# A hybrid RetNet/HGRN2 layer on eight cores: the first value unit's past tiles computed beside the first forget unit, the gate's product spread, single waits taken out

## The chip, the cores and the metric

The kernel runs on all 8 NeuronCores of one Trainium2 chip. Each core runs the same program on its own copy of the inputs and writes 128 of the 1024 output rows; nothing is exchanged between cores. The metric is the device time in microseconds of the slowest core.

## The reference, cut to what matters

```python
mod = silu(c) @ w_ada + b_ada                       # 2048 x 6144
shift, scale, gate = jnp.split(mod, 3, axis=-1)
h = layernorm(x) * (1 + scale) + shift              # 1024 x 2048
rq, rk, rv, rg, hq, hf, hi, hg = jnp.split(h @ w_in, SPLIT_POINTS, axis=-1)
ret = rmsnorm(retention(rotary(rq), rotary(rk), rv)) * silu(rg)      # 4 heads, 128 / 256
hgo = rmsnorm(hgrn2(hq, hf, hi, lb)) * hg_norm_w * silu(hg)          # 8 heads, 128 / 128
y = concat([ret, hgo]) @ w_out
out = layernorm(alpha * x + gate * y) * ln_w + ln_b
```

HGRN2 is a gated linear recurrence: the state of a head is decayed by a forget factor made from `hf`, and takes in the outer product of a key (also made from `hf`) and a value `hi`. All data is float32. Every large product is made of three products of split numbers (high x high, high x low, low x high).

## The kernel before

**Rows.** A core's own 128 rows are the last of its 8 row tiles; the 7 tiles ahead of it are "past" rows, needed for the recurrent states alone. `h` lies transposed in SBUF as 16 k-tiles (`h_hi`, `h_lo`), 1024 rows wide.

**Start.** The x tiles are normalized and turned. Then w_ada's shift and scale columns (33.5 MB) are streamed in 32 chunks of 1 MB (`ada_in`, four buffers, two DMAs each). Four chunks make one block j of 8. VectorE multiplies each of a chunk's four k-slices by its column of silu(c) and adds (`ada_add`, L1384), TensorE sums the result over the partitions (`mod_sums(j)`, 8 products with one moving column), VectorE adds the bias (`mod_columns(j)`), ScalarE then modulates k-tiles 2j and 2j+1 and rounds them to `h_hi`, and VectorE makes `h_lo` (`low_h(j)`). VectorE's order in a block is: two chunks, `mod_columns(j-1)`, one weight split, two chunks, `low_h(j-1)`.

**Units.** After that the work is a list of units (`UNIT`) of 8 steps. A step takes k-tiles 2kp and 2kp+1 of a 256 column weight slice of 256 KB. An "all" step makes the product for all 8 row tiles in the four banks of `main`: 24 matmuls with 512 moving columns in a forget unit (`hf`), 48 with 256 in a value or key unit (`hi`, `rk`). An "own" step is for the own tile alone: 6 matmuls with 256 columns in the bank `own`. The order is hf0 (all), hq0 (own), hi0 (all; own hg0), hf1 (all; own hq1), hi1, ..., hf3, hi3, rk0, rk1, then the last gate units, the retention part `G`, and the output product over w_out (64 steps of 3 matmuls with 512 columns). hf0 runs inside the start: `all_step(0, kp)` needs `h_ready` of k-tile 2kp+1, and the TensorE program has `mod_sums(kp+2)` behind it.

**Weights.** A ring of 8 slots (`w_raw`) is filled by SyncE's DMA queue in program order, each load waiting until its slot's last user is done; ScalarE makes `w_high` (L1019) and VectorE `w_low` (L1415). The ada loads are in the same queue. The eight first ring loads stand between the ada chunks 0 to 3 and 4 to 7.

**Chains beside the units.** The head pair n: ScalarE's exps, logs and keys (`forget_exps`, `forget_logs`, `forget_keys`), VectorE's scans (`running_decay`), GpSimd's `decay_keys`, TensorE's turns (`kturn`), then scores, state, output and mix. Pair 0 has its exps during hq0, logs to turns during hi0, scores to mix during hf1. The gate columns of w_ada (64 loads) are multiplied by VectorE (`gate_add`), one with each all step from hi0 to rk1.

**Retention and end.** In `G` the keys are multiplied with x tiles (four slots `x_raw`, centred by GpSimd), the result is modulated, split and multiplied with the value weights. Ten output weights are loaded ahead of the output product. `lnw_bc` and `lnb_bc` are loaded by GpSimd's queue three quarters through it.

Of the kernel before, what the change touches and what calls it, by code (L numbers as in the profile page):

```python
# [18 lines left out]
ACT = mybir.ActivationFunctionType  # L19
# [6 lines left out]
P = 128  # L26
# [13 lines left out]
W = 256  # L40
STEPS = 8
RING = 8
OUT_RING = 24
ABUFS = 4
SMALLS_AFTER = 5
XSLOTS = 4
E_SLOTS = 10
# [9 lines left out]
UNIT.append(("hi", 0, C_HI, C_HG))  # L57
# [16 lines left out]
ALSO = {UNIT_NO["rk", _q]: C_RG + W * _q for _q in range(RET_HEADS // 2)}  # L74

OWN_AT = {}
for _u, (_kind, _i, _, _own) in enumerate(UNIT):
    if _own is not None:
        OWN_AT[{"rk": "rq", "hf": "hq", "hi": "hg"}.get(_kind, _kind), _i] = "own", _u
    if _u in ALSO:  # L80
        OWN_AT["rg", _i] = "also", _u
# [3 lines left out]
SECOND_HALF = (("rg", 0), ("rg", 1), ("rg", RET_HEADS - 1))  # L85


GATE_UNIT, GATE_BLOCKS = UNIT_NO["hi", 0], D // 512
GATE_STEPS = NK * GATE_BLOCKS


RING_STEPS, GATE_AT = [], {}
for _u, (_kind, _i, _all, _own) in enumerate(UNIT):
# [6 lines left out]
    for _kp in range(STEPS):  # L100
        if _all is not None:
            RING_STEPS.append(("all", _u, _kp))
        if _own is not None:
            RING_STEPS.append(("own", _u, _kp))
        if _u in ALSO:
            RING_STEPS.append(("also", _u, _kp))
        if _u >= GATE_UNIT and _all is not None and len(GATE_AT) < GATE_STEPS:
            GATE_AT[_u, _kp] = len(GATE_AT)
            RING_STEPS.append(("gate", 0, GATE_AT[_u, _kp]))
assert len(GATE_AT) == GATE_STEPS  # L110

# [3 lines left out]
GATE_SUM_AT = {at: n // NK for at, n in GATE_AT.items() if n % NK == NK - 1}  # L115
K_ORDER = list(range(NK // 2, NK)) + list(range(NK // 2))
OUT_ORDER = [(k, nb) for k in K_ORDER[:-4] for nb in range(4)] + [(k, nb) for nb in range(4) for k in K_ORDER[-4:]]
# [8 lines left out]
START_SPLITS = STEPS + 2  # L126
START_LOADS = 4
# [51 lines left out]
for _step in ([step for step in RING_STEPS if step not in _rg2] + _rg2[:STEPS // 2] + LATE_OWN[:XE_SLOTS]  # L179
              + _rg2[STEPS // 2:] + LATE_OWN[XE_SLOTS:] + [("out", 0, j) for j in range(len(OUT_ORDER))]):  # L180
    _kind, _u, _n = _step
    if _kind != "gate":
        _ends_bank = _kind == "out" and OUT_ORDER[_n][0] == K_ORDER[-1] or _kind in ("all", "own", "also") and _n == STEPS - 1
# [25 lines left out]
RET_MIX_AT = tuple(12 + 7 * r for r in range(RET_HEADS))  # L209
# [4 lines left out]
for _n in range(HG_HEADS // 2):  # L214
# [46 lines left out]
def hymba_layer(nc, x, c, positions, core_tab, w_ada, b_ada, w_in, lb_logits, hg_norm_w, w_out, ln_w, ln_b, out):  # L261
# [21 lines left out]
    HOWN, KW, XS, XE, EX = 0, 8 * KB, 22 * KB, 36 * KB, 44 * KB  # L283
# [12 lines left out]
    ew_high, k_at = place("ew_high", EX, [P, E_SLOTS, 512], F32R)  # L296
    ew_low, _ = place("ew_low", H_LO + EX, [P, E_SLOTS, 512], F32R)
    ew_raw, _ = place("ew_raw", H_LO + EX, [P, E_SLOTS, 512])
# [7 lines left out]
    xw_high, k_at = place("xw_high", x_at, [P, 3, 512], F32R)  # L306
    xw_low, _ = place("xw_low", H_LO + x_at, [P, 3, 512], F32R)
    xw_raw, _ = place("xw_raw", H_LO + x_at, [P, 3, 512])
# [38 lines left out]
    x_mean = stats[:, 0:2 * NT].rearrange("p (t two) -> p t two", two=2)[:, :, 0]  # L347
    x_rstd_all = stats[:, 0:2 * NT].rearrange("p (t two) -> p t two", two=2)[:, :, 1]
# [19 lines left out]
    k_dec, _ = place("k_dec", at, [P, 2, PRE])  # L368
# [23 lines left out]
    sin_t, at = place("sin_t", at, [P, NT, 64])  # L392
    gt_shift, r_at = place("gt_shift", V_AT, [P, 2 * W])
# [41 lines left out]
    ada_used = sem("ada_used")  # L435
# [9 lines left out]
    own_done, own_read = sem("own_done"), sem("own_read")  # L445
    filled = {bank: sem(f"{bank}_filled") for bank in ("sc0", "sc1", "aux")}
# [16 lines left out]
    mhi_ready, mlo_ready, diag_ready = sem("mhi_ready"), sem("mlo_ready"), sem("diag_ready")  # L463
    late_in, norm_in = sem("late_in"), sem("norm_in")
# [28 lines left out]
    def slot_of(slot, ring, extra, x_extra, k_extra, xe):  # L493
        if slot < RING:
            return ring[:, slot, :]
        if slot >= OUT_RING:
            return xe[:, slot - OUT_RING, :]
        if slot < RING + E_SLOTS:
            return extra[:, slot - RING, :]
        slot -= RING + E_SLOTS  # L500
        return x_extra[:, slot, :] if slot < 3 else k_extra[:, slot - 3, :]
# [9 lines left out]
    def raw_of(step):  # L511
        if step[0] == "x":
            return x_raw[:, step[2] % XSLOTS, :]
        return slot_of(ring_slot(step)[0], w_raw, ew_raw, xw_raw, kx_raw, xe_raw)

    def low_of(step):
        if step[0] == "x":
            return x_low[:, step[2] % XSLOTS, :]
        return slot_of(ring_slot(step)[0], w_low, ew_low, xw_low, kx_low, xe_low)

    def high_of(step):
        if step[0] == "x":
            return x_high[:, step[2] % XSLOTS, :]
        return slot_of(ring_slot(step)[0], w_high, ew_high, xw_high, kx_high, xe_high)
# [19 lines left out]
    def _(sp):  # L544
        def ada(i):

            if i >= ABUFS:
                sp.wait_ge(ada_used, 4 * (i - ABUFS + 1))
# [6 lines left out]
        def ring_load(step):  # L555
# [7 lines left out]
            elif kind == "out" and n < E_SLOTS:  # L563
                last_k_step(sp, STEPS - 1)
                hown_copied(sp)
                sp.wait_ge(own_done, OWN_NO[OWN_NAME["own", LAST_OWN]])
            elif kind == "out" and n < OUT_RING and slot >= RING:
                sp.wait_ge(gt_done, NK)
            elif kind == "out" or i >= RING:
# [14 lines left out]
                elif b_kind == "all":  # L584
                    sp.wait_ge(bank_done[3], ALL_NO[b_u])
                elif b_kind in ("own", "also"):
# [3 lines left out]
            if kind in ("all", "own", "also"):  # L590
                col = ALSO[u] if kind == "also" else UNIT[u][2 if kind == "all" else 3]
# [30 lines left out]
        for i in range(4, 8):  # L622
            ada(i)
        issued = RING
        for j in range(2, NK // 2):
            for i in range(4 * j, 4 * j + 4):
                ada(i)
            if j >= START_LOADS:

                ring_load(RING_STEPS[issued])  # L630
                issued += 1
        for step in RING_STEPS[issued:]:
# [1374 lines left out]
```

## Time and profile before

| what | value |
|---|---|
| median of 3 runs | 940.6 us (938.52 to 946.75) |
| profiled execution, its own time | 939.16 us |
| its span (slowest core, 7) | 937.4 us |
| spans of the eight cores | 920.8 to 937.4 us |
| granted TensorE clock, mean per core | 0.920 to 0.942 |
| TensorE busy | 839.3 us (90%) |
| VectorE / ScalarE / GpSimd busy | 556.2 / 379.7 / 159.8 us |

The own time is 1.8 us longer than the span, and 1.4 us below the median. Times inside the profile are counted from the span's start. The profile gives each instruction's start and duration; matmuls overlap, so the distance of their starts, not their duration, is what each costs. In a timeline a row with a count merges that many equal instructions, and the bracket at its end is the engine's idle time ahead of it with what ended it.

### The profile page before, as it was taken

The page shows a single profiled execution, that of the slowest core. Times are in us where ns is not written, and L with a number is a line of the kernel's source. Part 1 is how long each engine was busy: PE and PEld are TensorE (multiplying, and loading weights), DVE is VectorE, ACT ScalarE, POOL GpSimd, SP SyncE. Part 2 cuts the span into 40 slices and gives each one's busy share as a digit, 9 for nine tenths or more (in the row PEclk, how much of TensorE's full clock was granted, in tenths as well). Part 3 has the DMA queues.
Part 4 walks back from the last instruction along what each step waited for, and adds up shares of the span by engine and source line. Part 5 has one row for each costly group of instructions (what it writes and reads, how often), then busy time and mean ns, then how long its engine had stood idle before and what let it go on. Part 6 is the DMA issues. An engine that isn't in the chain of part 4 may idle for free.

```text
span 937.4 us, 13453 instructions; the slowest of 8 cores (920.8 to 937.4 us)
## 1 busy us (share of the span) xinstructions
PE 839.3 (90%) x5297; PEld 765.0 (82%) x5297; DVE 556.2 (59%) x922; ACT 379.7 (41%) x619; POOL 159.8 (17%) x186
## 2 busy tenths in 40 slices
PE   2616767999999999999999999999999999999994
PEld 2515655899888998889988999999999788788882
DVE  5969889437443273433743256454728656774778
ACT  2613424563123622246322363224425545442762
POOL 0000000004100050000600005071501622210241
PEclk9866777899999999999999999999999988999887
DMA  9999998254334333334333433445348354542892
GB/s 272 305 263 296 274 290 262 61 143 112 92 111 129 109 113 112 97 117 122 116 102 101 124 114 109 118 136 146 102 138 238 93 182 137 160 137 73 242 316 116
DMA packets 126959, 147.17 MB, mean 157 GB/s; under 512 B 7832, under 2 KB 104432, under 8 KB 125488
## 3 DMA queue, kind: packets, MB, share of 16 engines
q1 hardware_dynamic: 125664, 142.80, 52.3%
q0 software_dynamic: 512, 3.41, 0.9%
q8 instruction: 42, 0.69, 0.3%
q10 hardware_dynamic: 720, 0.10, 0.1%
q14 instruction: 21, 0.17, 0.1%
HBM read 145.23 MB, written 1.05 MB: 156 GB/s over the span
## 4 chain that ended last, share of the span: by engine, by line
PE 72%; DMA 12%; DVE 9%; SPq 2%; DVEq 2%; issue 1%; ACT 1%; ACTq 0%
PE main L664 50%; PE own L664 11%; DMA ada_in<-w_ada 7%; PE sc L664 6%; PE aux L664 3%; DMA w_raw<-w_in 3%; DVE ada_sum L1384 2%; SPq L552 2%; DMA w_raw<-w_out 2%; DMA x_in<-x 1%; DVE stats L1390 1%; DVE w_low L1415 1%; DVEq L1387 1%; ACT w_high L1019 1%; PE sc L848 0%
## 5 line engine op out<-in xcount | busy, mean ns | idle before, releaser
L1415 DVE TENSOR_TENSOR w_low<-w_raw,w_high 128x512 fp32r<-128x512 f32 x232 | 170.2, 758 | 215.5 <-ACT w_high L1019 214.7
L1019 ACT ACTIVATE w_high<-w_raw 128x512 fp32r<-128x512 f32 x238 | 146.3, 628 | 272.4 <-DMA w_raw<-w_in 267.8
L664 PE MATMUL main<-w_high,h_hi 128*128 128x256 f32 x768 | 221.8, 289 | 0.0
L664 PE MATMUL main<-w_high,h_lo 128*128 128x256 f32 x768 | 220.0, 286 | 0.0
L664 PE MATMUL main<-w_low,h_hi 128*128 128x256 f32 x768 | 220.0, 286 | 0.0
L664 PEld LDWEIGHTS main<-w_low,h_hi 128*128 128x128 f32 x768 | 151.0, 197 | 0.0
L664 PEld LDWEIGHTS main<-w_high,h_hi 128*128 128x128 f32 x768 | 150.9, 196 | 0.0
L664 PEld LDWEIGHTS main<-w_high,h_lo 128*128 128x128 f32 x768 | 150.9, 196 | 0.0
L664 PE MATMUL main<-h_hi,w_high 128*128 128x512 f32 x256 | 107.7, 421 | 0.6 <-DVE v_buf L1473 0.6
L664 PE MATMUL main<-h_lo,w_high 128*128 128x512 f32 x256 | 104.6, 408 | 0.0
L664 PE MATMUL main<-h_hi,w_low 128*128 128x512 f32 x256 | 104.0, 406 | 0.0
L1918 POOL COPY k_own<-g_k 128x128 f32<-128x128 f32 x8 | 4.4, 547 | 499.0 <-DVE g_s L1614 499.0
L1384 DVE SCALAR_TENSOR_TENSOR ada_sum<-ada_in,vecs,ada_sum 128x512 f32<-128x512 f32 x112 | 76.5, 746 | 12.0 <-DMA ada_in<-w_ada 11.9
L664 PE MATMUL sc<-ones,ada_sum 128*128 128x1 f32 x128 | 28.1, 350 | 48.6 <-DVE ada_sum L1384 48.6
L664 PEld LDWEIGHTS sc<-ones,ada_sum 128*128 128x128 f32 x128 | 27.4, 325 | 51.4 <-DVE ada_sum L1384 51.4
L664 PEld LDWEIGHTS main<-h_hi,w_high 128*128 128x128 f32 x256 | 51.7, 202 | 10.9 <-issue 0.8
L664 PEld LDWEIGHTS main<-h_hi,w_low 128*128 128x128 f32 x256 | 51.0, 199 | 11.7
L664 PEld LDWEIGHTS main<-h_lo,w_high 128*128 128x128 f32 x256 | 51.6, 202 | 10.0
L664 PE MATMUL own<-w_high,h_hi 128*128 128x256 f32 x192 | 54.9, 286 | 0.9 <-DVE w_low L1415 0.9
L664 PE MATMUL own<-w_low,h_hi 128*128 128x256 f32 x192 | 54.9, 286 | 0.0
L664 PE MATMUL own<-w_high,h_lo 128*128 128x256 f32 x192 | 54.9, 286 | 0.0
L1027 ACT ACTIVATE lnx_t<-lnx_t,vecs 128x1024 f32<-128x1024 f32 x16 | 19.8, 1236 | 79.2 <-DVE vecs L1427 79.2
(304 smaller groups left out, 1538.9 us busy)
## 6 DMA issues: line engine op xcount, KB each, us to landing
w_raw<-w_in SPq DMA_DIRECT2D x216, 256.0 KB, 3.6
ada_in<-w_ada SPq DMA_DIRECT2D x64, 512.0 KB, 9.7
w_raw<-w_ada SPq DMA_DIRECT2D x64, 256.0 KB, 2.9
x_in<-x SPq DMA_DIRECT2D x8, 1024.0 KB, 18.4
ew_raw<-w_out SPq DMA_DIRECT2D x30, 256.0 KB, 8.9
x_raw<-x SPq DMA_DIRECT2D x16, 448.0 KB, 4.0
w_raw<-w_out SPq DMA_DIRECT2D x22, 256.0 KB, 8.8
xw_raw<-w_out SPq DMA_DIRECT2D x6, 256.0 KB, 8.0
```

What stands on the lines that cost most here:

```text
L552: sp.dma_start(ada_in[i % ABUFS][:, :, 256 * h:256 * h + 256], cols[:, :, h, 256 * j:256 * j + 256]).then_inc(ada_loaded[i % ABUFS], 16)
L664: return nc.tensor.matmul(*a, skip_group_check=True, **k)
L1019: fn(high_of(step), raw_of(step), ACT.Copy).then_inc(w_hi_ready, 1)
L1027: fn(lnx_t[:, k, :], lnx_t[:, k, :], ACT.Identity, bias=shift_t[:, k:k + 1], scale=scale1_t[:, k:k + 1])
L1384: stt(out=acc, in0=w, scalar=c_k, in1=acc, op0=ALU.mult, op1=ALU.add).then_inc(ada_used, 1)
L1387: dve.drain()
L1390: nc.vector.bn_stats(stats[:, 32 + 6 * j:38 + 6 * j], x_in[t][:, j * 512:(j + 1) * 512])
L1415: tt(low_of(step), raw_of(step), high_of(step).bitcast(F32), ALU.subtract).then_inc(w_lo_ready["dve"], 1)
L1918: nc.gpsimd.tensor_copy(k_own[:, cc * P:(cc + 1) * P], g_k[:, cc, OWN])
```

## The change

- The unit hi0 (all; own hg0) becomes hv0, an own unit for the own tile of the value columns. Its 7 past tiles are computed by new "early" steps in the banks `own`, `sc0`, `sc1` and the first half of `aux`, one beside each all step of hf0, in two halves (tiles 0 to 3, tiles 4 to 6) with `mod_sums(kp+1)` between them. `mod_sums` moves to the second half of `aux`. VectorE copies the four banks (`read_early`).
- In the first 8 ada chunks TensorE takes one of the four k-slices itself (`mod_product`, 4 matmuls with one column).
- VectorE's order in a block becomes: one chunk, `mod_columns(j-1)`, then twice (one chunk, one split, one `low_h`), one chunk. `low_h` and TensorE's wait go by single k-tiles. The ring loads of the start go two behind each block.
- hg0 becomes a third slice ("also") of hf1. The chain of pair 0 is spread over hq0, hv0, hf1 and hi1. The gate's products run from hf1 to rk0, two in eight of the steps.
- In the retention part: single waits of a head instead of a pair, the last two own products in `main`'s bank 0, head 2's weighting and one x tile's centring and `gate_diagonal` on ScalarE, three x slots instead of four. Twelve output weights ahead instead of ten, an output ring of 25, and the `lnw_bc`, `lnb_bc` loads at the end of SyncE's queue.

```diff
-XSLOTS = 4
-E_SLOTS = 10
+XSLOTS = 3
+E_SLOTS = 12
...
-UNIT.append(("hi", 0, C_HI, C_HG))
+UNIT.append(("hv", 0, None, C_HI))
...
+ALSO[UNIT_NO["hf", 1]] = C_HG
...
+        if _u == 0:
+            RING_STEPS.append(("early", 0, _kp))
...
-GATE_UNIT, GATE_BLOCKS = UNIT_NO["hi", 0], D // 512
+GATE_UNIT, GATE_BLOCKS = UNIT_NO["hf", 1], D // 512
+GATE_TWICE = [(UNIT_NO["hi", 1], _kp) for _kp in range(6)] + [(UNIT_NO["hf", 2], _kp) for _kp in (2, 3)]
...
+for _u, _step, _jobs in (
+        (0, 1, ("qturn",)), (0, 3, ("kturn0", "kturn1")), (0, 4, ("kturn2", "kturn3")),
+        (0, 5, ("scores0",)), (0, 6, ("scores1", "hg_state")), (0, 7, ("hg_o",)), (1, 4, ("mix",))):
...
-        for i in range(4):
-            ada(i)
-        sp.dma_start(masks[:], masks_dram).then_inc(tables_in, 16)
-        for step in RING_STEPS[:RING]:
-            ring_load(step)
...
+        for j in range(NK // 2):
             for i in range(4 * j, 4 * j + 4):
                 ada(i)
+            if j == 0:
+                sp.dma_start(masks[:], masks_dram).then_inc(tables_in, 16)
+            for step in RING_STEPS[2 * j:2 * j + 2]:
+                ring_load(step)
...
+        def early_step(kp, banks):
+
+            step = ("early", 0, kp)
+            slot, _ = ring_slot(step)
+            wait_lo(pe, step)
+            for b in banks:
+                bank = (own, sc0, sc1, aux)[b]
+                if b == 0 and kp == 0:
+                    pe.wait_ge(smalls_placed, 1)
+                elif b == 3:
+                    pe.wait_ge(mod_ready, min(kp + 2, NK // 2))
...
+        all_step(0, 0)
+        mod_product(6)
+        early_step(0, (0,))
+        mod_product(7)
+        early_step(0, (1,))
+        mod_sums(1)
+        early_step(0, (2, 3))
+        for kp in range(1, STEPS - 1):
+            all_step(0, kp)
+            early_step(kp, (0, 1))
+            mod_sums(kp + 1)
+            early_step(kp, (2, 3))
+        all_step(0, STEPS - 1)
+        early_step(STEPS - 1, (0, 1, 2, 3))
...
-                if u == 0 and kp < STEPS - 2:
-                    mod_sums(kp + 2)
...
         for j in range(1, NK // 2):
-            for i in range(4 * j, 4 * j + 4):
-                ada_add(i)
-                if i == 4 * j + 1:
-                    mod_columns(j - 1)
-                    split_lo(RING_STEPS[0:2] if j == 1 else RING_STEPS[j:j + 1])
-            low_h(j - 1)
+            ada_add(4 * j)
+            mod_columns(j - 1)
+            for part in (1, 2):
+                ada_add(4 * j + part)
+                split_lo(RING_STEPS[2 * j - 3 + part:2 * j - 2 + part])
+                low_h(2 * j - 3 + part)
+            ada_add(4 * j + 3)
...
+        def read_early():
+            for b, bank in enumerate((own, sc0, sc1, aux)):
+                tiles = 2 if b < 3 else 1
+                dve.wait_ge(early_done, b + 1)
+                nc.vector.tensor_copy(v_buf[:, 2 * b:2 * b + tiles, :],
+                                      bank[:, 0:tiles * W].rearrange("p (t n) -> p t n", t=tiles)).then_inc(early_read, 1)
...
-                if j == 3 * len(OUT_ORDER) // 4 - 1:
-                    pool.wait_ge(gt_done, NK)
-                    pool.dma_start(lnw_bc[:], ln_w.to_broadcast([P, D])).then_inc(norm_in, 16)
-                    pool.dma_start(lnb_bc[:], ln_b.to_broadcast([P, D])).then_inc(norm_in, 16)
```

## Rows read from the trace of the kernel before

**Rows 1.** Stretches: TensorE, its loads, VectorE, ScalarE, GpSimd busy, clock, DMA share, GB/s
```profile
140.00:160.00 20.00, 16.86 (x60) 13.71 (x59) 17.75 (x30) 6.53 (x7) 0.00 (x0) 0.73 0.97 294
20.00:34.00 14.00, 7.26 (x57) 6.15 (x56) 13.41 (x21) 9.23 (x22) 0.00 (x0) 1.00 1.00 322
890.00:900.00 10.00, 10.00 (x41) 8.26 (x41) 8.89 (x16) 8.68 (x19) 5.03 (x4) 0.81 1.04 353
```

**Rows 2.** TensorE's waits from 50 to 185 us: total, times, longest
```profile
PE sc L664 <- DVE ada_sum L1384: 48.6, 8, 14.9
```

**Rows 3.** Timeline of TensorE in the start: start, duration, instruction
```profile
57.16 3.57 PE L664 MATMUL sc<-ones,ada_sum 128*128 128x1 f32 x16 [10.17 <-DVE ada_sum L1384]
75.62 3.57 PE L664 MATMUL sc<-ones,ada_sum 128*128 128x1 f32 x16 [14.89 <-DVE ada_sum L1384]
79.05 0.77 PE L664 MATMUL main<-h_hi,w_high 128*128 128x512 f32 x1
79.63 0.63 PE L664 MATMUL main<-h_lo,w_high 128*128 128x512 f32 x1
80.05 0.63 PE L664 MATMUL main<-h_hi,w_low 128*128 128x512 f32 x1
...
89.67 3.57 PE L664 MATMUL sc<-ones,ada_sum 128*128 128x1 f32 x16 [3.33 <-DVE ada_sum L1384]
...
164.51 3.57 PE L664 MATMUL sc<-ones,ada_sum 128*128 128x1 f32 x16 [3.62 <-DVE ada_sum L1384]
```

**Rows 4.** Timeline of VectorE and ScalarE in the start
```profile
61.38 0.88 DVE L1380 TENSOR_SCALAR ada_sum<-ada_in,vecs 128x512 f32<-128x512 f32 x2 [4.28 <-DMA ada_in<-w_ada]
...
82.59 0.15 DVE L1427 SCALAR_TENSOR_TENSOR vecs<-sc,smalls_t 128x2 f32<-128x2 f32 x1
82.66 0.68 DVE L1415 TENSOR_TENSOR w_low<-w_raw,w_high 128x512 fp32r<-128x512 f32 x1
...
82.77 1.24 ACT L1027 ACTIVATE lnx_t<-lnx_t,vecs 128x1024 f32<-128x1024 f32 x1 [9.40 <-DVE vecs L1427]
...
83.25 2.73 DVE L1384 SCALAR_TENSOR_TENSOR ada_sum<-ada_in,vecs,ada_sum 128x512 f32<-128x512 f32 x4
...
84.09 1.06 ACT L1029 ACTIVATE h_hi<-lnx_t 128x1024 fp32r<-128x1024 f32 x1
...
89.54 2.35 DVE L1433 TENSOR_TENSOR h_lo<-lnx_t,h_hi 128x1024 fp32r<-128x1024 f32 x2
```

**Rows 5.** The chain that ended last, 188 to 276 us: start, duration, work
```profile
188.00 5.76 PE main L664 x48
...
243.04 5.71 PE main L664 x24
...
269.92 5.48 PE main L664 x24
```

**Rows 6.** First and last of ScalarE's nine steps from logs to keys, pair 0
```profile
200.00 2.01 ACT L1175 ACTIVATE g_s<-g_s,ones 128x2048 f32<-128x2048 f32 x1
...
209.86 2.15 ACT L1195 ACTIVATE g_s<-g_s,vecs 128x896 f32<-128x896 f32 x2
```

**Rows 7.** Scans on VectorE, then first and last of six steps on GpSimd
```profile
214.75 3.93 DVE L1614 TENSOR_TENSOR_SCAN g_s<-g_s,ones 128x896 f32<-128x896 f32 x2
...
218.75 0.34 POOL L1918 COPY k_own<-g_k 128x128 f32<-128x128 f32 x1 [217.43 <-DVE g_s L1614]
...
223.17 2.12 POOL L1920 TENSOR_TENSOR k_dec<-g_k,g_s 128x895 f32<-128x895 f32 x1
```

**Rows 8.** Loads to landing: the ring's (count, KB, median us), the x tiles'
```profile
w_raw<-w_in SPq DMA_DIRECT2D x216, 256.0 KB, 3.6
...
DMA to landing us min/median/max: 3.7/4.0/8.8
```

**Rows 9.** First and last of TensorE's ten waits from 185 us on
```profile
PE main L664 <- DVE w_low L1415: 1.7, 2, 0.9
...
PE sc L664 <- DVE kw_lo L1519: 0.5, 1, 0.5
```

More of the change, by code:

```diff
@@ L182 @@
     if _kind != "gate":
-        _ends_bank = _kind == "out" and OUT_ORDER[_n][0] == K_ORDER[-1] or _kind in ("all", "own", "also") and _n == STEPS - 1
+        _ends_bank = (_kind == "out" and OUT_ORDER[_n][0] == K_ORDER[-1]
+                      or _kind in ("all", "early", "own", "also") and _n == STEPS - 1)
         USED_NO[_step] = None if _ends_bank or _kind in ("wa", "wb") else 1 + sum(v is not None for v in USED_NO.values())
@@ L748, in own_step @@
                     rows = hown_part[hp][:, k, :] if u > LAST_K else h_part[hp][:, k, OWN]
-                    last = mm(own[:, cols], rows, (high_of, low_of)[wp](step)[:, kk * W:(kk + 1) * W],
+                    last = mm(main[:, 0, cols] if u > LAST_K else own[:, cols], rows, (high_of, low_of)[wp](step)[:, kk * W:(kk + 1) * W],
                               start=(k == 0 and i == 0 and name not in SECOND_HALF), stop=(k == NK - 1 and i == 2))
@@ L781, in times_values @@
                 for i, (hp, wp) in enumerate(PARTS):
-                    mm(main[:, 2 + q, :], hown_part[hp][:, k, :], w_part[wp][:, slots[q], :],
-                       start=(k == 0 and i == 0), stop=(k == NK - 1 and i == 2))
+                    last = mm(main[:, 2 + q, :], hown_part[hp][:, k, :], w_part[wp][:, slots[q], :],
+                              start=(k == 0 and i == 0), stop=(k == NK - 1 and i == 2))
+            if k == NK - 1:
+                last.then_inc(values_done, 1)
+            if k == 0:
+                pe.wait_ge(own_read, OWN_NO["rg", RET_HEADS - 1])
             pe.wait_ge(gt_ready, k + 1)
@@ L1022, in _ @@
         for j in range(NK // 2):
-            for step in RING_STEPS[0:2] if j == 0 else RING_STEPS[j + 1:j + 2]:
+            for step in RING_STEPS[2 * j:2 * j + 2]:
                 w_hi(step)
@@ L1165, in forget_exps @@
                 wait_filled(act, "scores1", n - 1)
-            for b in range(4):
+            for b in banks:
                 cc, hs = b // 2, slice(b % 2 * 512, (b % 2 + 1) * 512)
@@ L1758, in _ @@
                 continue
+            steps = SPLITS_AT[u, n]
             if u and n == 0:
+                if UNIT[u - 1][0] == "hi":
+                    i = UNIT[u - 1][1]
+                    wait_filled(dve, "kturn3", i)
+                    read_banks(u - 1, v_buf)
+                    split_lo(SPLITS_AT[u - 1, STEPS - 1][-1:])
                 chains(u, n)
-            split_lo(SPLITS_AT[u, n])
+            if UNIT[u][0] == "hi" and n == STEPS - 1:
+                steps = steps[:-1]
             if AT_STEP[n_at - 1] in GATE_SUM_AT:
+                split_lo(steps)
                 gate_columns(GATE_SUM_AT[AT_STEP[n_at - 1]])
-            if (u, n) in GATE_AT:
-                gate_add(GATE_AT[u, n])
+                for gate in GATE_AT.get((u, n), ()):
+                    gate_add(gate)
+            else:
+                for gate in GATE_AT.get((u, n), ()):
+                    gate_add(gate)
+                split_lo(steps)
             if u and n:
```

357 lines of the change are left out of this document (251 added, 106 removed).

## The prediction

> **What bounds the kernel now.** I read the page's forty slices first, for where TensorE isn't full: in the start alone. Then its waits, split at 185 us: 48.6 us in eight waits ahead of that point, all for VectorE's ada sums [rows 2], and ten waits of 0.5 to 1.7 us behind it [rows 9], together 10.2 us. So behind 185 us the kernel is bound by TensorE's own work, and ahead of it by the ada stream. The stretch of 140 to 160 us shows how: DMA share 0.97 at 294 GB/s, VectorE busy 17.75 of 20, TensorE 16.86 but at a granted clock of 0.73 [rows 1]. The timeline says what the clock is. After a wait of 3.33 us the sums run their 16 records in 3.57 us, and after such a row the matmuls with 512 columns start 0.42 us apart (80.05 less 79.63) [rows 3]: the 1.2 GHz level. In steady work 24 of them take 5.48 us, 0.228 us each, and 48 with 256 columns 5.76 us, 0.120 us each [rows 5]: the 2.4 GHz level. Six such waits and clock drops, one in each block of about 15 us (75.6 us for the second sums, 164.5 for the eighth, 14.8 us a block [rows 3]), are what can be filled.
>
> **Past tiles moved into the start.** hi0's 48 matmuls a step become 42 early ones and 6 own ones of hv0. The count of matmuls is the same; where they run differs. At 2.4 GHz an early step is 42 x 0.120 = 5.04 us [rows 5]. All steps, early steps and sums of one block are 5.48 + 5.04 + about 2.0 (16 records at half of 3.57, plus start [rows 3]) = 12.5 us, which fits the 14.8 us block. What matters is the chain inside a block, since `mod_sums(kp+1)` now stands behind all step kp and half an early step, where `mod_sums(kp+2)` stood behind all step kp.
>
> I follow it from the end c of `mod_columns(j)`. VectorE: one chunk 4 x 0.67 = 2.7, one split 0.6, one `low_h` 1.15 [rows 4] = c+4.4; ScalarE's 1.24 + 1.06 [rows 4] lies beneath. TensorE's first k-tile starts at c+4.5 and takes 2.75. VectorE's next chunk, split and `low_h` end at c+8.9, so the second k-tile runs c+9.0 to c+11.7. Half an early step (24 x 0.120) ends at c+14.6, the sums at c+16.6, the columns at c+16.9. VectorE itself needs 14.7 a block, DMA 4.19 MB of ada and 0.52 MB of weights at 294 GB/s, 16.0 us [rows 1]. The period is thus 16.9 us, set by this chain, longer than the 14.8 of now. TensorE is idle in it from 2.2 us behind the sums to c+4.5 (2.5 us) and between the k-tiles (1.7 us). Whether the clock falls in such gaps no row says outright: from 20 to 34 us TensorE was busy 7.26 of 14 us, in idle pieces of 2.1 us, at a granted clock of 1.00, while gaps of 3.33 us and more ended at 1.2 GHz [rows 1, 3]. I take a drop in one block of four, 2.5 to 3 us each: **17.6 us a block**. Bounds: 16.0 (DMA alone) and 20 (a drop in each).
>
> **The first blocks.** The first sums start at 57.16 [rows 3]; four slices fewer on VectorE (4 x 0.67) put them at 54.5, their end at 58. Chunk 4 now has 2 ring loads ahead of it, not 8: 1.5 MB less at 294 GB/s is 5.3 us, so it lands at 56.1, not 61.4 [rows 4], and its three slices are done at 58.1. Columns at 58.4. Chunk 5 lands 3.6 us behind chunk 4; with 2.0 of slices, 0.6 and 1.15 the first k-tile starts at 63.5, where all step 0 started at 79.05 [rows 3]. At 1.2 GHz it takes 5.1, the second about 4, then two TensorE products (8 records each, about 1 us), 2.9 us of early work and the sums: the second sums end at **79**, as now (79.2). What is gained by the early start goes into the early step. The products on TensorE themselves cost 8 x 1 us, beside waits.
>
> **End of the start.** Eighth sums: 79 + 6 x 17.6 = 184.6 (now 168.1 [rows 3]). Behind them: columns 0.3, ScalarE 4.7 for two k-tiles, `low_h` 1.2, second k-tile 2.75, early step 5.04, and semaphores: 14.4. The past tiles are done at **199**.
>
> **hq0 and hv0.** The sixteen own steps are 11.5 us of matmuls at 0.72 (an eighth of 5.76 [rows 5]), but each takes a load of 256 KB, 0.9 us at 294 GB/s, and the ring holds 8. hv0's loads start as hq0's slots come free, and land 3.6 us later [rows 8]. ScalarE has 0.62 for each of some 12 splits there, and pair 0's two logs and an exp of 2 us each [rows 6] in the same queue: hv0's last splits wait behind them. I get 14.3 us: hf1 starts at **213.3**. Bounds: 11.5 (nothing late) and 18 (ScalarE's 13.4 us of work in a row behind the last exps of `forget_exps`). `read_early`'s four copies are hidden beside the last early step's banks, except the last (0.7), which hq0 doesn't need.
>
> **hf1.** It takes hg0 as a third slice (8 x 0.72 = 5.8), and pair 0's turns (28 + 2 of them, 3.2 us), which lay in hi0 before. Its chain must now fit: keys end on ScalarE at about hf1+12 (12 us from logs to keys before, of which the logs are now ahead [rows 6]), scans and sums of logs 4.7, GpSimd 6.5 (218.75 to 225.29) [rows 7]: hf1+24 to 25. The first turns stand behind step 3, at hf1+27. Cover 2 to 3 us; if it is gone, TensorE waits for the excess once. VectorE stands in `level_args` for the same signal, with step 4's splits behind it: I take 1 us. So hf1's start of 213.3 compares with 213.3 + 5.8 + 3.2 + 1 = 223.3 against 243.0 now [rows 5]: **19.7 us less**.
>
> **The small parts.** The ten waits behind 185 us hold 10.2 us [rows 9]. Single heads' waits, `main`'s bank 0 for the late own products, `gate_diagonal` on ScalarE and the spread gate products each aim at one of 0.5 to 1.7 us; what comes next is the same splits. I take 3.5 us, of 0 to 7. The third x slot gone is a cost: an x tile is now loaded one product (8 us) before ScalarE reads it; 4.0 landing and 1.7 centring leave 2.4 us, and the longest landing of 8.8 [rows 8] would eat them once or twice: 0 to 5 us, taken as nothing, since the median landing of 4.0 is the nearest to most of the 13 tiles. Two more output weights ahead and the `lnw_bc`, `lnb_bc` loads behind all of them take 2 MB out of the way of the last weights; but SyncE's queue issues them when its last weight's slot is free, and TensorE works there without a gap at a clock of 0.81 [rows 1], so this is worth at most the w_low wait of 1.7 us, already counted [rows 9].
>
> **Sum.** 19.7 + 3.5 = 23.2 us off the profiled execution's own 939.2: 916. The median of the runs stands 1.4 higher: **917**.
>
> **The rivals.**
> - *The chain in a block is shorter than I make it* (VectorE's order leaves the second k-tile earlier, the DMA is the bound): 16.0 to 16.5 a block, 1.1 to 1.6 less, times six, 7 to 10 us: **909**. For it: 294 GB/s is met in the row. Against: the one chunk between the two `low_h` is fixed.
> - *The clock falls in every block.* 20 us a block: 14.4 us more, **931**. For it: the 2.5 us gap is close to those of 3.33 us that ended at 1.2 GHz. Against: the stretch from 20 to 34 us.
> - *The denser start is granted 0.81.* In the last stage, with all cores at dense work, the clock is 0.81 [rows 1]. In the chain of a block 7.6 us are TensorE's; at 0.81 they are 9.4: 18.7 a block, 7 us more, plus hf1's neighbourhood: **925**. The Trainium skill's page "TensorE: Matmul & The Clock Gate", Part 1, section "Seeing it yourself", states that a die falls to 13/16 of the clock once three of its cores run dense matmuls; that speaks against work packed into a stage where all eight cores now have gaps. The row's 0.81 agrees with the figure.
> - *Slower than before: the start never leaves 1.2 GHz.* The place is the blocks of the start; the price is 24 x 0.42 + 42 x 0.22 + 3.6 = 22.9 us of TensorE a block, which then is the bound. Six blocks at 22.9 end at 216, all else the same: 32 us more, **949**. It decides from 21.5 us a block on. For it: the granted clock there is 0.73 now. Against: an average of 0.73 means that the clock rises in each block already, with 5.5 us of dense matmuls in it, and the new block has 7.7 us of them in a row.
> - *The freed time is taken by what follows:* hv0 starved and pair 0's chain late in hf1 by 5 us and more: **924**. Also the case in which the change doesn't do what it says, as TensorE would only wait elsewhere.
>
> **How the numbers follow.** A comparison here can tell about 1% (9.4 us) from no change. Chances: forecast (912 to 922) 0.42, shorter chain 0.20, drops in every block 0.12, clock of 0.81 0.10, late hf1 0.08, slower 0.04, and 0.04 for something unseen of either sign. Below 904 lies only a chain at DMA's pace together with all of the 7 us of small parts; above 932 the slower rival and the worst of the drops. Range **904 to 932**. Faster than 931.2: 0.86; within 1%: 0.09; slower: 0.05.
>
> **What would show it.** Right: sums of the eight blocks 17 to 18 us apart, the last near 181 to 185; gaps of TensorE of about 2.5 and 1.7 us in each block; the granted clock of the start near 0.9; hf1 starting near 213 and its first turns without a wait; waits behind 230 us of about 6 us in all. Wrong: blocks of 20 us and more with pitches of 0.42 us, hf1's turns or step 4 waiting, x tiles late in `G`.

## The result

The kernel after takes 902.9 us (median of 6 runs, 898.9 to 904.6), the kernel before in the same rounds 944.3 (6 runs, 938.5 to 948.6): ratio 0.956, with an interval of 0.951 to 0.960. Forecast were 917 and a range of 904 to 932. The direction was right; the gain was 41 us, not 23, and the time lies below the range. In a few executions of either kernel all four cores of one die were granted far less (a mean clock of 0.79 to 0.91) and took some 30 to 90 us more; such dies are left out below, where cores or pairs of cores are counted or spans compared.

The spans of the profiled execution, core by core, are the first view to read:

```profile
core 0: 886.3 us, clock 0.973
core 1: 899.5 us, clock 0.972
...
```

The others lie between these spans, at a clock of 0.973 to 0.977. The mean clock of every core is 0.03 to 0.05 higher than before. The two stretches that answer to [rows 1], on core 1 (us; TensorE, its loads, VectorE, ScalarE, GpSimd busy; clock, DMA share, GB/s), and the waits of TensorE ahead of 185 us, which answer to [rows 2]:

```profile
140.00:160.00 20.00, 14.87 (x91) 12.91 (x91) 17.11 (x28) 7.01 (x8) 0.00 (x0) 1.00 0.97 295
865.00:875.00 10.00, 10.00 (x46) 8.04 (x45) 10.00 (x11) 9.23 (x18) 6.35 (x4) 1.00 1.03 368
```
```profile
PE main L706 <- DVE h_lo L1619: 23.5, 11, 3.6
PE aux L706 <- DVE ada_sum L1571: 3.9, 1, 3.9
...
```

In 140 to 160 us of this core 91 records run where 60 did, at a clock of 1.00 instead of 0.73, with the DMA engines as full as before. The 48.6 us in eight waits have become 28.3 in fourteen (two short ones aren't shown). One block on VectorE and TensorE shows the chain that the prediction follows (start, duration, idle time ahead):

```profile
132.40 0.15 DVE L1614 SCALAR_TENSOR_TENSOR vecs<-aux,smalls_t 128x2 f32<-128x2 f32 x1
132.47 2.73 DVE L1571 SCALAR_TENSOR_TENSOR ada_sum<-ada_in,vecs,ada_sum 128x512 f32<-128x512 f32 x4
135.12 0.68 DVE L1602 TENSOR_TENSOR w_low<-w_raw,w_high 128x512 fp32r<-128x512 f32 x1
135.72 1.22 DVE L1619 TENSOR_TENSOR h_lo<-lnx_t,h_hi 128x1024 fp32r<-128x1024 f32 x1
136.85 2.73 DVE L1571 SCALAR_TENSOR_TENSOR ada_sum<-ada_in,vecs,ada_sum 128x512 f32<-128x512 f32 x4
...
140.11 1.22 DVE L1619 TENSOR_TENSOR h_lo<-lnx_t,h_hi 128x1024 fp32r<-128x1024 f32 x1
...
149.08 0.15 DVE L1614 SCALAR_TENSOR_TENSOR vecs<-aux,smalls_t 128x2 f32<-128x2 f32 x1
```
```profile
137.08 0.47 PE L706 MATMUL main<-h_hi,w_high 128*128 128x512 f32 x1 [2.54 <-DVE h_lo L1619]
137.39 0.40 PE L706 MATMUL main<-h_lo,w_high 128*128 128x512 f32 x1
...
141.38 0.50 PE L706 MATMUL main<-h_hi,w_high 128*128 128x512 f32 x1 [1.29 <-DVE h_lo L1619]
```

From one pair of columns to the next are 149.08 - 132.40 = 16.7 us (16.9 forecast). TensorE idles 2.54 and 1.29 us (2.5 and 1.7 forecast), and behind both gaps of this block matmuls with 512 columns start 0.23 us apart: no drop of the clock. That isn't so in every block. On core 0 the same wait is followed by a drop:

```profile
131.11 0.47 PE L706 MATMUL main<-h_hi,w_high 128*128 128x512 f32 x1 [2.54 <-DVE h_lo L1619]
...
132.13 0.63 PE L706 MATMUL main<-h_lo,w_high 128*128 128x512 f32 x1
132.56 0.63 PE L706 MATMUL main<-h_hi,w_low 128*128 128x512 f32 x1
```

From 132.1 to 135.5 us its clock is 0.50, the first k-tile takes 4.4 us instead of 2.75, and the second follows without a wait: the drop has filled the gap between the two, and the block takes 16.67 us all the same. Behind the first block each core has six more. In 30 of these 48 a piece of 3.4 or 6.8 us at 0.50 begins, and 23 of the 30 take no more than 16.94 us; the 18 without one take 16.65 to 16.89. Six take 17.8 to 19.8 us, all of them with a drop.

The stretch of hf1, which answers to [rows 5], and the waits of core 1 behind 185 us, which answer to [rows 9]:

```profile
213.33:278.90 65.57, 65.28 (x375) 56.80 (x373) 37.54 (x71) 30.70 (x48) 15.77 (x21) 1.00 0.42 124
```
```profile
PE sc L936 <- DVE o_ret L1802: 2.6, 1, 2.6
PE main L706 <- DVE ew_low L1602: 2.3, 3, 1.0
PE main L706 <- DVE h_lo L1619: 1.8, 1, 1.8
PE own L706 <- DVE w_low L1602: 1.6, 1, 1.6
...
```

### The profile page after: what moved, and what is told of

It reads as the page before. It is cut to its first block and busy times, and to the rows that moved or that the text cites. A ratio compares the mean times of both kernels' runs of the same rounds, so it can differ in the third digit from the quotient of the medians.

```text
span 899.5 us, 13632 instructions; the slowest of 8 cores (886.3 to 899.5 us)
## 1 busy us (share of the span) xinstructions
PE 821.5 (91%) x5361; PEld 747.4 (83%) x5361; DVE 561.0 (62%) x908; ACT 392.0 (44%) x656; POOL 159.7 (18%) x183
## 5 line engine op out<-in xcount | busy, mean ns | idle before, releaser
L706 PE MATMUL main<-w_high,h_hi 128*128 128x256 f32 x640 | 182.8, 286 | 1.1 <-DVE w_low L1602 1.1
L706 PE MATMUL main<-w_high,h_lo 128*128 128x256 f32 x640 | 181.1, 283 | 0.0
L706 PE MATMUL main<-w_low,h_hi 128*128 128x256 f32 x640 | 181.1, 283 | 0.0
L706 PEld LDWEIGHTS main<-w_high,h_hi 128*128 128x128 f32 x640 | 122.7, 192 | 1.6 <-DVE w_low L1602 1.6
L706 PEld LDWEIGHTS main<-w_low,h_hi 128*128 128x128 f32 x640 | 122.8, 192 | 0.0
L706 PEld LDWEIGHTS main<-w_high,h_lo 128*128 128x128 f32 x640 | 122.7, 192 | 0.0
L706 PE MATMUL own<-w_high,h_hi 128*128 128x256 f32 x240 | 68.4, 285 | 2.2 <-DVE w_low L1602 1.6
L706 PE MATMUL own<-w_low,h_hi 128*128 128x256 f32 x240 | 67.9, 283 | 0.0
L1651 DVE SCALAR_TENSOR_TENSOR gate_acc<-w_raw,vecs,gate_acc 128x512 f32<-128x512 f32 x60 | 52.9, 882 | 1.1
L706 PEld LDWEIGHTS own<-w_high,h_hi 128*128 128x128 f32 x240 | 45.9, 191 | 4.8 <-DVE w_low L1602 3.0
L1150 ACT ACTIVATE lnx_t<-lnx_t,vecs 128x1024 f32<-128x1024 f32 x16 | 19.8, 1235 | 65.0 <-DVE vecs L1614 65.0
```

The costliest lines, as they stand in the source:

```text
L706: return nc.tensor.matmul(*a, skip_group_check=True, **k)
L1150: fn(lnx_t[:, k, :], lnx_t[:, k, :], ACT.Identity, bias=shift_t[:, k:k + 1], scale=scale1_t[:, k:k + 1])
L1651: stt(out=gate_acc[:], in0=w_raw[:, slot, :], scalar=cond[:, k:k + 1], in1=gate_acc[:], op0=ALU.mult, op1=ALU.add).then_inc(gate_used, 1)
```

## The experiments

For the core by core numbers I take the middle core of an execution (for each quantity the median of its eight cores), since the slowest changes from one to the next. Where spans are compared over many runs, they are medians of all cores whose mean clock isn't lowered as the stretches at 0.81 in a profile lower it (0.94 and not 0.97 in the kernel after and its relatives, 0.90 to 0.93 and not 0.94 to 0.95 in the kernel before). Each group of runs below had the kernel before measured beside it.

**The kernel before, once more.** No edit.

> The kernel before, unchanged, looked at once more. The open question is the 14 us that the changed kernel gained beyond the forecast. The trace of before has a third clock level: on its slowest core, 7, some 146 us at a granted clock of 0.81 (61, 61, 38, 38, 106, 106, 146, 146 us on cores 0 to 7), the trace of after has none on any core. Theory clock: this is a property of the kernel before, not of that one execution: the look shows again 30 to 150 us at 0.81 on most cores, mean clocks of 0.92 to 0.94, and a time of 938 to 949 us. Rival: it was that execution or that chip alone: no 0.81 and mean clocks near 0.95.

944.4 us. None of its cores was granted 0.81 at any time, where in the profile that the forecast used core 7 had it for 146 us in all:

```profile
...
core 1: 942.5 us, clock 0.941
...
core 5: 924.1 us, clock 0.949
...
core 7: 930.8 us, clock 0.940
```

In 12 runs beside it the kernel before took 945.2 (937.7 to 951.5). So its 940.6 was 4 to 5 us on the lucky side, and it takes 944 us without any piece at 0.81. This trace against that of the kernel after gives the account, middle core against middle core: hf1 starts at 244.2 and 210.4, hi1 at 303.4 and 276.1 (27.3 us less). From hi1 to the last value unit 225.7 and 227.6 (1.9 more). From there to the first product of G 201.2 and 197.1, G 131.9 and 128.1, the output products 57.7 and 52.6: 13.0 us less behind the value units, where the forecast had 3.5 for all small parts.

**The early steps behind the start.** All edits but the cover; the early weights are loaded behind those of the all steps.

```diff
         for kp in range(1, STEPS - 1):
             all_step(0, kp)
-            early_step(kp, (0, 1))
             mod_sums(kp + 1)
-            early_step(kp, (2, 3))
         all_step(0, STEPS - 1)
-        early_step(STEPS - 1, (0, 1, 2, 3))
+        for kp in range(STEPS):
+            early_step(kp, (0, 1, 2, 3))
```

> The changed kernel with all eight early steps behind the last all step of the first forget unit, none beside it; the weights are loaded in that order. Theory cover: the blocks shorten to VectorE's or DMA's 15 us, 11 us less by the last sums, but 35 to 40 us of early steps stand bare: 25 to 30 us slower, 928 to 933 us. Theory clock: the gaps in the start are back as before, and all cores go from gaps to dense work together; if that is what brings 0.81, it is back too, with 60 us and more a core, and the time is 935 to 945. Rival: the cover is worth only what it gave in the forecast, 20 us: 923 us.

929.4 us, ratio 0.988 (0.984 to 0.991). Its hi1 starts at 304.1 on the middle core, as before; G takes 128.0 and the output products 52.4. So the cover is worth 304.1 - 276.1 = 28.0 us, and the other 12 to 15 (12 of the middle core's span, 15 of the time) are won behind the start.

**VectorE's old order in a block.** The columns stand behind two chunks again, and both low parts of h behind all four.

```diff
             ada_add(4 * j)
+            ada_add(4 * j + 1)
             mod_columns(j - 1)
-            for part in (1, 2):
-                ada_add(4 * j + part)
-                split_lo(RING_STEPS[2 * j - 3 + part:2 * j - 2 + part])
-                low_h(2 * j - 3 + part)
+            split_lo(RING_STEPS[2 * j - 2:2 * j])
+            ada_add(4 * j + 2)
             ada_add(4 * j + 3)
+            low_h(2 * j - 2)
+            low_h(2 * j - 1)
```

> The changed kernel with VectorE's order in a block as before: two chunks, the columns, both splits, two chunks, both low_h. Theory chain: low_h of the first k-tile ends 7.8 us behind the columns instead of 4.4, and the columns wait for a second chunk; the block goes from 16.7 to 18.3 us, seven of them 11 us: 914 us, with longer gaps of TensorE and more drops of the clock perhaps 918. Rival DMA (the stream sets the block): no change, 903 us.

933.9 us, ratio 0.990 (0.986 to 0.994): 31 us more than the kernel after, twice the expectation. The block on core 7:

```profile
146.37 0.15 DVE L1614 SCALAR_TENSOR_TENSOR vecs<-aux,smalls_t 128x2 f32<-128x2 f32 x1
146.44 1.28 DVE L1602 TENSOR_TENSOR w_low<-w_raw,w_high 128x512 fp32r<-128x512 f32 x2
147.64 5.39 DVE L1571 SCALAR_TENSOR_TENSOR ada_sum<-ada_in,vecs,ada_sum 128x512 f32<-128x512 f32 x8
152.94 2.35 DVE L1619 TENSOR_TENSOR h_lo<-lnx_t,h_hi 128x1024 fp32r<-128x1024 f32 x2
...
166.72 0.15 DVE L1614 SCALAR_TENSOR_TENSOR vecs<-aux,smalls_t 128x2 f32<-128x2 f32 x1
```
```profile
154.31 0.77 PE L706 MATMUL main<-h_hi,w_high 128*128 128x512 f32 x1 [5.79 <-DVE h_lo L1619]
```
```profile
146.30:166.60 20.30, 14.51 (x83) 12.83 (x83) 13.77 (x22) 5.53 (x6) 0.00 (x0) 0.83 0.76 236
```

The block is 20.35 us: the first k-tile starts 7.9 us behind the columns instead of 4.7, and as the idle time is one piece of 5.79 us, the clock falls too (0.83 in the stretch; each later block of every core has 6.8 us or more at 0.50), with no gap behind it that could take the drop up. The DMA share is 0.76: the stream waits for the chain, not the chain for it. VectorE's new order is as necessary as the cover: with the early steps in place but the old order the gain of the start is gone (hi1 starts at 309.4 on the middle core, 303.4 in the kernel before).

**Where the sums stand.** The whole early step behind them.

```diff
             all_step(0, kp)
-            early_step(kp, (0, 1))
             mod_sums(kp + 1)
-            early_step(kp, (2, 3))
+            early_step(kp, (0, 1, 2, 3))
```

> The changed kernel with the sums of the next block ahead of the whole early step instead of between its halves. Theory chain (a block's 16.7 us are the way from the columns over low_h, both k-tiles and half an early step to the next sums): the chain loses 24 x 0.12 = 2.9 us, to 13.8; then VectorE's 14.1 to 14.7 or DMA's 16.0 (4.72 MB at 294 GB/s) bound the block. If DMA's, 0.7 us a block and 5 us in all: 898 us; if VectorE's, 2 us a block: 888 us. Rival DMA (the stream already sets 16.7): no change, 903 us.

909.6 us, ratio 0.964 (0.957 to 0.970). Seven of its 20 pairs of cores were at a mean clock of 0.94, and the two of them in the profile had stretches of 146 to 156 us at 0.81; the cores without took 890.9 in the median, where those of the kernel after took 894.0. In its one run without such a pair it took 898.2. On the middle core the first block takes 18.3 us (19.9 in the kernel after); the six others take 16.8 each in the mean of all cores (17.0). Without half an early step the chain is 13.8 us by the estimate above, so something else now holds the block at nearly the same length: it is the stream, as VectorE's waits show. With the sums first (core 5, 77 to 175 us), and in the kernel after (core 1, 80 to 182 us):

```profile
DVE ada_sum L1568 <- DMA ada_in<-w_ada: 8.2, 7, 2.1
DVE ada_sum L1564 <- DMA ada_in<-w_ada: 5.5, 5, 1.3
```
```profile
DVE vecs L1613 <- PE aux L706: 13.8, 6, 3.2
DVE ada_sum L1567 <- DMA ada_in<-w_ada: 3.7, 3, 1.6
```

VectorE's waits for the stream have grown from 4.6 us (a row of 0.9 isn't shown) to 13.7, and those for the sums have shrunk from 13.8 to 2.1: two limits lie within a few tenths of a us of each other, and one edit moves only one.

**Both low parts first.**

```diff
             mod_columns(j - 1)
             for part in (1, 2):
-                ada_add(4 * j + part)
                 split_lo(RING_STEPS[2 * j - 3 + part:2 * j - 2 + part])
                 low_h(2 * j - 3 + part)
-            ada_add(4 * j + 3)
+            for part in (1, 2, 3):
+                ada_add(4 * j + part)
```

> In each block of the start VectorE makes both splits and both low parts of h right behind the columns and adds the three other ada chunks after them. Theory one (the block of the kernel after is set by VectorE's order: columns, chunk, low part, chunk, low part, half an early step, sums, 16.7 us): both k-tiles' low parts are there 3.8 us behind the columns, all step and half the early step end at 11.1, the third chunk at 12.0, the sums at 14.3, so that the ada stream (16.0 us a block) becomes the bound. The columns of the first and the eighth block then stand 117 us apart, not 123, and the kernel takes 897 (894 to 900). Rival (the ada stream or the clock sets the block already): 123 us apart, 903 (901 to 905). Second rival (chunks added later free their buffers later, and the stream starves): over 125 us apart, 908 and more.

907.1 us, ratio 0.954 (0.945 to 0.963), and once more beside the kernel after:

> Both low parts first, once more, beside the kernel after. Theory one (its blocks are 0.4 to 0.6 us shorter each, and the past tiles end by that much earlier): 3 us less than the kernel after in the same rounds. Rival (what it wins in the blocks goes into later drops of the clock, as TensorE's idle time is now in one piece): the same within 2 us. Second rival: slower by 3 us or more, as the median of the first comparison, 907, would have it.

> The kernel after, once more, beside the one with both low parts first. Unchanged: 903 (899 to 907), ratio to before 0.956; columns of the first and the eighth block 122 us apart on the middle core. Whether pairs of cores are granted 0.81 in this execution no theory says; where they are, their spans are some 10 us above the others'.

908.5 us against 901.1 for the kernel after. From the first columns to the eighth are 120 us on the middle core, and 118 in the second execution (122 in both of the kernel after), where a later block takes 16.5 us in the mean. Two to four of the six us expected came. VectorE waits in every block for ScalarE's `h_hi`, which I had left out (second execution, core 7, 77 to 175 us):

```profile
DVE h_lo L1619 <- ACT h_hi L1152: 13.6, 12, 1.8
...
```

Cores without 0.81 took 890.3 against 893.1, the 3 us of theory one. But 8 of 24 pairs had it, and 1 of 22 in the kernel after, and the slowest core decides. So the time is that of the second rival, and neither this order nor the one before it beats the kernel after.

**No products on TensorE.** `PE_CHUNKS = 0`, and the eight `mod_product` calls dropped.

> The kernel after with all four products of every ada chunk on VectorE, none on TensorE. Theory one (VectorE sets the first two blocks): it has eight slices more, 8 x 0.67 = 5.4 us, of which TensorE's product steps took back some 2 in the second block: the second sums 4 us later, 907 (905 to 909). Rival (the first chunks' landing sets them): 903 (901 to 905).

907.7 us, ratio 0.957 (0.947 to 0.966); cores without 0.81 895.5. The first columns come 2.2 us later (60.5, 58.3 on the middle core), the second 1 us earlier, the eighth 2.2 later, and hi1 starts 1.8 us later. The products gain 2 us; the time of 907.7 meets the expected 907 by luck, as the slowest core of two runs lies in a pair at the low mean clock. The expected 4 included a second block in which they cost TensorE what they save VectorE.

**Only the edits behind the value units**, on the kernel before: three x slots and twelve weights ahead, single heads, the late own products in `main`, `gate_diagonal`, the norm's loads.

> The kernel before with only the edits behind the forget and value units: three x slots, twelve weights ahead, single heads' waits, late own products in main's bank 0, the third head and the third slice on ScalarE, gate_diagonal on ScalarE, norm weights loaded by SyncE. Theory one (the gain that the forecast missed lies in these small edits, as the stages from the last value unit on are 10 us shorter in the kernel after): 935 (932 to 938), against 944 before. Rival (those stages are shorter because VectorE comes to them less late, by the order at the seams of the units): 942 (940 to 945).

927.3 us, ratio 0.981 (0.975 to 0.987): 15 to 18 us less than the kernel before beside it (18 by the ratio, 15 by the medians without its three runs of 994 us and more), where 6 to 12 were expected. On the middle core 919.2 against 932.8, 12.5 of the 13.6 us in the three stages: 197.2, 128.0, 53.1. What these edits remove is best seen in the kernel before, core 7 of the run above. TensorE's waits from 715 to 920 us, and three stretches of it:

```profile
PE main L664 <- DVE ew_low L1415: 2.7, 1, 2.7
PE aux L664 <- DVE k_late L1486: 2.0, 1, 2.0
PE aux L664 <- DVE gate_diag L1744: 1.1, 1, 1.1
...
PE own L664 <- ACT g_late L1061: 0.8, 1, 0.8
...
```
```profile
723.00:728.00 5.00, 4.61 (x27) 4.64 (x28) 4.91 (x7) 3.49 (x6) 0.00 (x0) 0.66 0.06 19
861.30:919.00 57.70, 54.04 (x215) 41.19 (x216) 46.32 (x74) 36.88 (x75) 21.67 (x16) 0.91 0.80 255
904.00:915.00 11.00, 7.40 (x19) 3.94 (x18) 6.38 (x9) 4.40 (x7) 2.31 (x2) 0.68 0.42 151
```

Behind the wait of 2.0 us the clock is 0.66 over five us; behind that of 2.7 matmuls of 512 columns start 0.42 us apart and the records of this core show 10.2 us at 0.50. A wait of 2 to 3 us with dense work behind it can thus cost 2 to 5 us more than its row says (half of 3.4 and of 10.2 us). In the profile that the forecast used, the same stage of core 7 ran with a long stretch at 0.81 (a mean of 0.85), and TensorE waited only 1.7 us for the low parts there [rows 9]. That the slower TensorE hid the lateness fits the stage's length, which on the middle core was no longer for it (some 56 us, some 58 here); no run shows it alone. The same core with these edits alone:

```profile
723.00:728.00 5.00, 4.99 (x32) 4.29 (x32) 3.44 (x6) 4.45 (x11) 2.04 (x6) 1.00 0.08 27
848.00:904.00 56.00, 52.57 (x239) 41.61 (x238) 47.91 (x72) 36.41 (x75) 19.28 (x13) 1.00 0.81 262
```

**Parts of it.** Only the norm's loads moved:

```diff
+        sp.wait_ge(gt_done, NK)
+        sp.dma_start(lnw_bc[:], ln_w.to_broadcast([P, D])).then_inc(norm_in, 16)
+        sp.dma_start(lnb_bc[:], ln_b.to_broadcast([P, D])).then_inc(norm_in, 16)
...
-                if j == 3 * len(OUT_ORDER) // 4 - 1:
-                    pool.wait_ge(gt_done, NK)
...
```

> The kernel before with one edit: the two loads of the norm's weights (2.1 MB) are issued by SyncE behind its last output weights, not by GpSimd in the middle of them. Theory one (they share the stream with the last output weights, which land late: ScalarE waits 5.8 us for one, TensorE 2.7 us for its low part, and its clock then stands at 0.50 for 10 us): the output stage takes 53.5 us, not 57.7, on the middle core, without a piece at 0.50 ahead of the last 12 us, and the kernel 4 us less than before. Rival (the forecast's: worth at most the one wait for w_low, 1.7 us, already counted): 57 us, no difference.

Output products 53.3 us on its four cores without 0.81, not 57.7; those cores over all its runs 921.7, against 926.8 for the kernel before beside it: 5 us, theory one. (Its time, 947.0 against 949.7, is that of cores at 0.81, which half of all pairs of both kernels had there.) What they waited for is in the kernel before, core 7, from 895 to 918 us, where of the 12.58 MB that moved from 870 to 920 us 2.10 were the norm's. ScalarE waits 5.8 us in one piece for a weight, and VectorE's split and TensorE stand behind it:

```profile
ACT ew_high L1019 <- DMA ew_raw<-w_out: 9.2, 4, 5.8
DVE ew_low L1415 <- ACT ew_high L1019: 3.9, 2, 3.0
```
```profile
q0 software_dynamic: 288, 2.10, 10.5%
...
lnw_bc<-ln_w POOLq DMA_DIRECT2D x1, 1024.0 KB, 10.7
lnb_bc<-ln_b POOLq DMA_DIRECT2D x1, 1024.0 KB, 15.9
```

Only single heads' waits in the retention (turned, weighted and split a head at a time, the third on ScalarE), only the edits inside G, and the norm's loads put back into the kernel after:

> The kernel before with only single heads' waits in the retention (keys turned, weighted and split a head at a time, the third head on ScalarE). Theory one (TensorE's wait of 2.1 us for k_late also costs half of the 3.4 us at a clock of 0.50 behind it): from the last value unit to the first product of G 198 us, not 201.2, on the middle core; the kernel 3 us less than before. Rival (what waits behind it takes the time): 201, no difference.

> The kernel before with only the edits inside G: gate_diagonal on ScalarE, the last own products in main's bank 0, ret_v copied when the values are done, the late mix a few products later. Theory one (G is 3.8 us shorter in the kernel after through these alone, by the waits for g_late, gate_diag and ret_s that they remove: 0.8, 1.1 and three of 0.3 to 0.5, 0.8): G 128.1 us on every core, not 131.9, everything else as before, some 4 us less on the middle core. Rival (one x slot less and two weights more ahead share in it, as transfers): 130 to 132.

> The kernel after with the norm's weights loaded by GpSimd in the middle of the output weights again. Theory one (their 2.1 MB share the full stream with the last output weights): output stage 57 us on the middle core, not 53; the kernel 4 to 5 us more than the kernel after. Rival (two more weights ahead hide it): 53 to 54, no difference.

> The kernel after, the reference of this comparison: 903 (899 to 907), output stage 53 us, G 128.1.

Heads: 198.5 us to G's first product, not 201.2, and 925.0 against 926.8 over all runs' cores without 0.81 (ratio of the times 1.005, 0.999 to 1.012: nothing to be told). G: 128.9 us on every core, not 131.9, and 924.9 against 926.0 (ratio of the times 1.002, 0.997 to 1.006: again nothing); the last 0.8 us is as long as the wait for `ret_s`, which is still there in this run and goes with the new order of the first output products. The norm's loads put back: 906.2 against 899.8, cores 895.1 against 892.2, the stage 54.3 against 53.4. That is about half the price that they have in the kernel before, and the expected 57 isn't reached. Two more weights ahead may hide the rest; no run has them alone.

**Only VectorE's order at the seams**, on the kernel before: value tiles copied ahead of the unit's last split, the gate's product ahead of the splits.

> The kernel before with only VectorE's order at the seams of the units changed: the value tiles are copied ahead of the last split of the value unit, and the gate's product is added ahead of the step's splits. Theory one (TensorE's waits for v_buf, gate_acc and the splits behind them, 4.4, 4.4 and 2.6 us on the slowest core, are what this order makes): 937 (933 to 940). Rival (the same work only changes places on VectorE, and the splits are late instead): 944 (942 to 947), or slower.

936.6 us, ratio 0.992 (0.988 to 0.996). The middle core gains 1.4 us (its output products even take 2.4 us longer); what shrinks is the distance to the slowest (5 us, not 10), since no core loses time at the seams. On the slowest core of the kernel before (core 1, 185 to 560 us) these waits had been

```profile
PE main L664 <- DVE v_buf L1473: 4.1, 3, 1.6
PE aux L664 <- DVE gate_acc L1462: 2.7, 3, 1.1
```

and from hi1 to the last value unit it took 231.6 us, core 0 229.7 and the others 225 to 227; with this order all eight take 224.5 to 225.5.

## Why the prediction was wrong

**What held.** The bound in the start, and the chain that took its place: 16.7 us a block where 16.9 was worked out, with both gaps. On the slowest core the first columns come at 59.2 (58.4 forecast), the second sums end at 80 (79), the past tiles are done at 199 (199) and hf1 starts at 213.33 (213.3). The last two meet the forecast by luck: the eighth sums end 2.3 us ahead of it (182.3, not 184.6), and the way from there to the past tiles takes 2 us more than the 14.4 counted, with the clock at 0.50 for 3.4 us behind a gap of 1.8 us. On the middle core hf1 starts at 210.4. The products of eight chunks on TensorE, the late keys that just fit into hf1, and x tiles with three slots without a wait of TensorE came as said. The rivals of a start at 1.2 GHz, of a drop in every block at 20 us each and of a starved hv0 are out by the same rows. That the chain is VectorE's was shown by the old order, which put 4 us a block back, with 6.8 us at 0.50 in each. Below 904 the forecast saw only a chain at DMA's pace together with all of 7 us of small parts; the time is 902.9 with the forecast's own chain.

**The step that failed: the small parts, 3.5 us.** They gave 11 us on the middle core (13.0 behind the value units less 1.9 in the middle), beyond their upper bound of 7 and more than all ten waits of [rows 9] together, and more on the slowest: alone on the kernel before, the edits behind the value units took 15 to 18 us off its time. Three faults. The waits were counted at their length, but a wait of 2 to 3 us also brought the clock down to 0.50 behind it for 3.4 to 10 us. They were read from one execution in which the output stage ran at 0.81, and there probably the slower TensorE hid VectorE's and the stream's lateness. And the norm's loads were dismissed because TensorE had no gap at 890 to 900 us, while the price falls due 10 us later, when the weights behind them are late: 5 us.

**The cover, 19.7 us.** It measured 27.3 to 28.0. hf1 was sized 10.0 us longer and is 6.0 longer (65.57 less 59.56), the third slice almost alone: the turns are 14 transposes and not the 28 counted, and `level_args` held up TensorE nowhere. The blocks took 17.0 us in the mean, not 17.6, and six blocks give 3.6 us. The drops were wrong in number and in price: I had taken one in a block of four at 2.5 to 3 us each, and there is one in 30 of 48 at some 0.5 us in the mean (17.1 against 16.7 us a block), as most fall where TensorE would have waited for VectorE's second low part anyway. The row that spoke against drops, 20 to 34 us at a clock of 1.00 [rows 1], also ended too early: the next one of the same core shows the clock falling.

```profile
34.00:42.00 8.00, 6.40 (x33) 5.60 (x32) 7.44 (x12) 5.11 (x11) 0.00 (x0) 0.57 1.05 314
```

**The base, 1.4 us.** The kernel before takes 942 to 950 in the five comparisons (its runs of 994 us and more set aside), 2 to 10 above the 940.6 on which the sum stood, and its time lies 12 us above the middle core's span, the kernel after's 9: the core that meets a seam or a drop of the clock changes from run to run, and the change removed such places.

**The clock of 0.81.** As a rival it was turned the wrong way. The Trainium skill's page "TensorE: Matmul & The Clock Gate", Part 1, section "Seeing it yourself", states that a third core with dense matmuls takes a die to 13/16. The measurement differs: all eight cores of the kernel after run dense from 65 us on, none of them has a piece at 0.81 in the profile above, and in three comparisons 1 of 62 pairs of cores showed the low mean clock that 0.81 leaves, while pairs of the kernel before had it in 70 of 124 on two chips and in none of 94 on two others. Where a pair has it, its cores take 12 to 16 us more (943.0 against 926.8 before, 904.5 against 890.3 with both low parts first, 902.6 against 890.9 with the sums first). In the profiles of the kernel after and these two relatives most of that lies in hf1, which takes 74 to 75 us on such cores and 65 to 67 on the others. So on two of the chips a part of the ratio (0.954 and 0.947) is that the kernel after is spared it. How large that part is in the ratio of 0.956 can't be told, as the clocks of only one execution of the kernel before are known there (all its pairs had pieces at 0.81, its middle core 932.3 us, against 932.8 without any in the later one). Why the kernel after is spared, and why two near relatives (sums ahead of the early step, both low parts first) aren't (7 of 20 and 11 of 42 pairs), no run here settles.

## What to carry to other kernels

Count a wait of TensorE by what follows it: look at the clock and at the distance of matmul starts for ten us behind it. Read the waits from several executions and from the middle and the slowest core, as a stretch at a low clock can hide the lateness of everything else. When work fills a wait, the order of the engine that feeds it matters as much as the work: here one long gap split in two left a second gap in which a drop of the clock cost almost nothing. Look at a row's neighbours, and at the other cores, before saying that the clock holds. A transfer that isn't needed soon goes behind the last one that is, even where TensorE looks full.

## What was not expected of the hardware

- With gaps of about 2.5 and 1.3 us in a block of 16.7 us the clock fell in 30 of 48 blocks and held in 18, and most blocks with a drop were no longer. With gaps of 5.79 us it fell in each block, and it fell behind one of 1.98 us in the retention too (0.66 over the next five us).
- The level of 0.81 came by pairs of cores (0 and 1, 2 and 3, and so on) and not by kernel alone: in one execution both low parts first had it on cores 0 and 1 only, for 158 us each.

```profile
core 0: 906.6 us, clock 0.939
core 1: 900.6 us, clock 0.941
core 2: 889.8 us, clock 0.971
```
